# Two-layer hybrid model with experts: expert numbers made earlier in the sort, down weights loaded in rows of 8192 B, identity products put into six waits of TensorE

## The diff under test

Three things are changed. The expert of each item, and with it `ctl`, is made by a function of its own that runs as piece 3 of the sort; the pieces that fill `item_pos` and `item_gate` move one piece back. The down weights of the feed-forward and of the experts are loaded so that a partition gets two neighbouring rows of the matrix, 8192 B in one row of the transfer, where it got two rows of 4096 B that lie apart; the transposes of the hidden values read every second column to fit, and in the half item a group of products reads two units. `keep_warm` puts 14, 20, 14, 10, 14 and 16 products of the identity with itself at six places of TensorE's program.

```diff
--- before.py
+++ after.py
@@ -143,6 +143,13 @@
     def rows(w, r0, n):
         return w[r0:r0 + n, :].rearrange("(k p) n -> p k n", p=P)
 
+    def row_pairs(w, r0, n):
+
+        return w[r0:r0 + n, :].rearrange("(b p i) n -> p b i n", p=P, i=2)
+
+    def every_second(block):
+        return block.rearrange("p (n i) -> p i n", i=2)
+
     source = {}
     for c in range(2):
         for n, w in (("k", attn_wk), ("q", attn_wq), ("v", attn_wv)):
@@ -154,11 +161,12 @@
         source[f"pg{c}"] = columns(ple_w_gate[0], c * CHUNK, CHUNK)
     source["pp"] = rows(ple_w_proj[0], 0, DP)
     FSTEPS = -(-FF // CHUNK)
+    pair_rows = [f"d{j}" for j in range(FSTEPS)]
     fwidth = [min(CHUNK, FF - j * CHUNK) for j in range(FSTEPS)]
     for j, w in enumerate(fwidth):
         source[f"g{j}"] = columns(ffn_w_gate[0], j * CHUNK, w)
         source[f"u{j}"] = columns(ffn_w_up[0], j * CHUNK, w)
-        source[f"d{j}"] = rows(ffn_w_down[0], j * CHUNK, w)
+        source[f"d{j}"] = row_pairs(ffn_w_down[0], j * CHUNK, w)
 
     with ExitStack() as ctx:
         def sb(name, shape, dt=F32):
@@ -311,7 +319,7 @@
         @block.sync
         def _(sp):
             def load_unit(s, half, src):
-                n = src.shape[1] * src.shape[2]
+                n = math.prod(src.shape[1:])
                 dst = raw[:, s, half * UNIT:half * UNIT + n].rearrange("p (k n) -> p k n", k=src.shape[1])
                 sp.dma_start(dst, src).then_inc(landed[s][half], 16)
 
@@ -330,6 +338,10 @@
                         sp.dma_start(dst, w[0, 4 * c:4 * c + 4].rearrange("n c d -> c n d")).then_inc(landed[s][0], 16)
                     return
                 src = source[name]
+                if name in pair_rows:
+                    for i in range(len(unit_of[name])):
+                        load_unit(s, i, src[:, i].rearrange("p i n -> p (i n)").unsqueeze(1))
+                    return
                 k = src.shape[1] // len(unit_of[name])
                 for i in range(len(unit_of[name])):
                     if name == "o1":
@@ -363,9 +375,8 @@
                         if kind == "d":
 
                             r = step * 2 * CHUNK
-                            both = moe_w_down[0][one, r:r + 2 * w, :].rearrange("e (c r) n -> (e c) r n", c=2)
-                            b = (2 * q + half) * P
-                            src = both[:, b:b + P, :].rearrange("c p n -> p c n")
+                            r += half * w + q * 2 * P
+                            src = moe_w_down[0][one, r:r + 2 * P, :].rearrange("e (p i) n -> p e (i n)", i=2)
                         else:
                             m = moe_w_gate if kind == "g" else moe_w_up
                             n = UNIT // (2 * w)
@@ -563,7 +574,8 @@
                     for t in range(tbs):
                         pe.wait_ge(hid_ready, tbs * j + (t + 1) + done)
                         for c in range(w // P):
-                            tr = pe.transpose(bank(g_banks[t][0], c * P, P), hid_at(t)[:, c * P:(c + 1) * P], ident[:])
+                            pair = every_second(hid_at(t)[:, (c // 2) * 2 * P:(c // 2 + 1) * 2 * P])
+                            tr = pe.transpose(bank(g_banks[t][0], c * P, P), pair[:, c % 2, :], ident[:])
                         tr.then_inc(hT_psum, 1)
 
             def down(j, us_of, base, th, tl, tbs, acc, steps, width):
@@ -621,6 +633,13 @@
             pe.wait_ge(x_in1, 16)
             turn(res, lambda half: None, 0, xT_psum)
 
+            def keep_warm(b, n):
+
+                for i in range(n):
+                    pe.matmul(bank(b, 0, P), ident[:], ident[:], start=True, stop=True)
+
+            keep_warm(6, 14)
+
             def turn_rows():
 
                 pe.wait_ge(prm_ready, 1)
@@ -772,6 +791,8 @@
             embedding(0, unit_of, 0, 2, added(4))
 
 
+            pe.wait_ge(gate_ready, 2)
+            keep_warm(4, 20)
             turn(xn, lambda half: pe.wait_ge(xn_ready, TB * (half + 1)), 4, xT_psum)
             transposed_project("x0", [bank(c, 0, SEQ) for c in range(4)], fresh=normed(3))
             transposed_project("x1", [bank(4 + c, 0, SEQ) for c in range(4)])
@@ -803,6 +824,7 @@
             pe.wait_ge(gelu_ready, 1)
             transposed_project("y1", [bank(4 + c, 0, SEQ) for c in range(4)])
             pe.wait_ge(sig_ready, 2)
+            keep_warm(0, 14)
             for c in range(2):
 
                 project(unit_of[f"ro{c}"], 0, "rows", D, xh[:, 4 * c:4 * c + 4, :], xl[:, 4 * c:4 * c + 4, :], TB,
@@ -827,6 +849,7 @@
             tr.then_inc(logits_ready, 1)
 
             chose = route[:, 4]
+            keep_warm(1, 10)
             pe.wait_ge(chosen, 1)
             pe.wait_ge(tri_ready, 1)
             pe.matmul(bank(6, 0, E), tri[:], chose[:, 0, :], start=True, stop=True)
@@ -902,10 +925,10 @@
                     if p == 1:
                         turn_sel(it)
                     pe.wait_ge(hid_ready, done + (p + 1))
-                    for j in range(2 * w // P):
-
-                        at = 2 * (j % (w // P)) + j // (w // P)
-                        tr = pe.transpose(bank(banks[0][at // 4], (at % 4) * P, P), m_hid[:, j * P:(j + 1) * P], ident[:])
+                    for at in range(2 * w // P):
+                        c = (at // 2 % 2) * w + (at // 4) * 2 * P
+                        tr = pe.transpose(bank(banks[0][at // 4], (at % 4) * P, P),
+                                          every_second(m_hid[:, c:c + 2 * P])[:, at % 2, :], ident[:])
                     tr.then_inc(hT_psum, 1)
                 gather(it + 1, HALF)
                 pe.wait_ge(hTh_ready, done + WIDE)
@@ -940,16 +963,18 @@
                         mm.then_inc(unit_used, 1)
 
                 def down_half(p):
-                    blocks = half_width[p] // P
-                    for i, u in enumerate(moe_unit["d", p]):
-                        w_in = landed_unit(u)
-                        for n in range(2):
-                            for t in range(2):
-                                mm = pe.matmul(ps[t * HALF:(t + 1) * HALF, moe_acc[0][n], :],
-                                               hT_half[:, i, t * HALF:(t + 1) * HALF],
-                                               w_in[:, t * D + n * BANK:t * D + (n + 1) * BANK],
-                                               start=(p == 0 and i == 0), stop=(p == WIDE - 1 and i == blocks - 1))
-                        mm.then_inc(unit_used, 1)
+                    units = moe_unit["d", p]
+                    for q in range(len(units) // 2):
+                        w_in = [landed_unit(u) for u in units[2 * q:2 * q + 2]]
+                        for i in range(2):
+                            for n in range(2):
+                                for t in range(2):
+                                    mm = pe.matmul(ps[t * HALF:(t + 1) * HALF, moe_acc[0][n], :],
+                                                   hT_half[:, 2 * q + i, t * HALF:(t + 1) * HALF],
+                                                   w_in[t][:, i * D + n * BANK:i * D + (n + 1) * BANK],
+                                                   start=(p == 0 and q == 0 and i == 0),
+                                                   stop=(p == WIDE - 1 and q == len(units) // 2 - 1 and i == 1))
+                        mm.then_inc(unit_used, 2)
 
                 for p in range(WIDE):
                     b = p % 2
@@ -965,12 +990,14 @@
                         turn_sel(it)
                     pe.wait_ge(hid_ready, done + (p + 1))
                     for c in range(half_width[p] // P):
-                        tr = pe.transpose(bank(b, c * P, P), h_half[:, c * P:(c + 1) * P], ident[:])
+                        pair = every_second(h_half[:, (c // 2) * 2 * P:(c // 2 + 1) * 2 * P])
+                        tr = pe.transpose(bank(b, c * P, P), pair[:, c % 2, :], ident[:])
                     tr.then_inc(hT_psum, 1)
                 gather(it + 1)
                 pe.wait_ge(hTh_ready, done + WIDE)
                 down_half(WIDE - 1)
 
+            keep_warm(1, 14)
             gather(0)
             full_item(0)
             half_item(0)
@@ -982,6 +1009,7 @@
                 half_item(pair)
             items = 2 * pairs
 
+            keep_warm(0, 16)
             pe.wait_ge(gh_ready, 2 * items + 2)
             pe.wait_ge(gl_ready, 2 * pairs + 2)
             turn_embedding(1, 1)
@@ -1978,10 +2006,7 @@
                     link(dve.tensor_tensor(sort_tmp, place_of, entries(values[:, t]), ALU.mult))
                     link(dve.tensor_reduce(items[:, t, 0:ITEMS], sort_tmp.rearrange("p n q e -> p n (q e)"), AX.X, ALU.add))
 
-            def number_items():
-                dve.memset(item_pos[:, :, ITEMS:], -1.0)
-                dve.memset(item_gate[:, :, ITEMS:], 0.0)
-                link(dve.tensor_scalar(item_pos[:, :, 0:ITEMS], item_pos[:, :, 0:ITEMS], -1.0, None, ALU.add))
+            def number_experts():
```

(10 more changed lines are left out.)

## What the kernel has to compute

```python
def swiglu(xn, wg, wu, wd):
    return (jax.nn.silu(xn @ wg) * (xn @ wu)) @ wd
...
    top_vals, top_idx = lax.top_k(logits, TOP_K)
    gates = jax.nn.softmax(top_vals, axis=-1)
...
    def expert_block(args):
        xb, e = args
        hb = jax.nn.silu(xb @ w_gate[e]) * (xb @ w_up[e])
        return hb @ w_down[e]
...
    for i in range(DEPTH):
        j = i // 2
        hn = rmsnorm(h, ln_mix[i])
        if i % 2 == 0:
            h = h + diff_attention(hn, attn_wq[j], ...)
            h = h + swiglu(rmsnorm(h, ln_ffn[i]), ffn_w_gate[j], ffn_w_up[j], ffn_w_down[j])
        else:
            h = h + recurrent_block(hn, lru_w_in_x[j], ...)
            h = h + moe_swiglu(rmsnorm(h, ln_ffn[i]), moe_w_router[j], moe_w_gate[j],
                               moe_w_up[j], moe_w_down[j])
        h = h + per_layer_embedding(h, p[i], ln_ple[i], ple_w_proj[i], ple_w_gate[i])
    return rmsnorm(h, ln_final)
```

## The kernel as it stood

| | |
|---|---|
| median of 3 runs | 1424.24 us (1422.96 to 1424.26) |
| the profiled execution's own time | 1423.56 us |
| its span in the profile | 1421.8 us |
| granted TensorE clock, mean | 0.978 of full speed |
| TensorE busy | 1317.3 us, 93% |
| VectorE busy | 789.0 us, 55% |
| ScalarE busy | 679.8 us, 48% |
| bytes moved | 432.23 MB, mean 304 GB/s |

### Its profile

The page is one execution under the profiler, slowest core; times in us unless marked ns, Lnnn a source line. Parts: engine busy times, 40 slices in busy tenths (PEclk is TensorE's granted clock), DMA queues, the critical chain, the costliest instruction groups (busy, mean ns, idle before and its releaser), DMA issues.

```text
span 1421.8 us, 17035 instructions
## 1 busy us (share of the span) xinstructions
PE 1317.3 (93%) x6440; PEld 945.1 (66%) x6440; DVE 789.0 (55%) x782; ACT 679.8 (48%) x760; POOL 23.8 (2%) x26
## 2 busy tenths in 40 slices
PE   7998999999897799999899999899999989999976
PEld 6775788888796677763368873367873367883345
DVE  5564654545688688840078851078861058871035
ACT  5465633444586566630067740066750056760025
POOL 2100000000010000000000000000000000000000
PEclk9998999999998899999999999999999999999988
DMA  9510954442563489599999999999999999999960
GB/s 352 215 59 31 390 179 154 142 170 92 183 237 124 152 303 337 208 409 409 402 409 409 402 408 409 402 408 409 402 409 409 403 408 409 402 410 403 403 265 30
DMA packets 137611, 432.23 MB, mean 304 GB/s; under 512 B 7233, under 2 KB 11954, under 8 KB 137538
## 3 DMA queue, kind: packets, MB, share of 16 engines
q1 hardware_dynamic: 136658, 430.09, 78.4%
q10 hardware_dynamic: 720, 1.06, 0.2%
q0 software_dynamic: 160, 0.03, 0.0%
HBM read 430.11 MB, written 1.05 MB: 303 GB/s over the span
## 4 chain that ended last, share of the span: by engine, by line
PE 77%; DMA 9%; DVE 7%; ACT 4%; issue 2%; SPq 1%; POOL 0%; DVEq 0%; ACTq 0%
PE ps L507 18%; PE ps L497 18%; PE ps L499 17%; PE ps L937 12%; DMA raw<-in_moe_w_gate 4%; PE ps L948 2%; DMA raw<-in_moe_w_up 2%; DVE w_lo L1524 2%; DMA raw<-in_ple_w_gate 2%; PE ps L862 1%; PE ps L844 1%; PE ps L908 1%; PE ps L657 1%; SPq L316 1%; DMA raw<-in_moe_w_down 1%
## 5 line engine op out<-in xcount | busy, mean ns | idle before, releaser
L1524 DVE TENSOR_TENSOR w_lo<-raw,w_hi 128x2048 fp32r<-128x2048 f32 x170 | 382.3, 2286 | 25.4 <-ACT w_hi L1023 12.4
L1023 ACT ACTIVATE w_hi<-raw 128x2048 fp32r<-128x2048 f32 x171 | 326.0, 1918 | 101.0 <-PE ps L507 92.7
L497 PE MATMUL ps<-w_hi,xh 128*128 128x512 f32 (+1 forms) x864 | 341.4, 397 | 24.7 <-DVE xl L1529 7.0
L499 PE MATMUL ps<-w_hi,xl 128*128 128x512 f32 (+1 forms) x864 | 337.7, 392 | 0.0
L507 PE MATMUL ps<-w_lo,xh 128*128 128x512 f32 (+1 forms) x864 | 224.2, 391 | 8.6 <-DVE w_lo L1524 8.0
L497 PEld LDWEIGHTS ps<-w_hi,xh 128*128 128x128 f32 x864 | 165.8, 192 | 63.5 <-issue 24.6
L937 PE MATMUL ps<-raw,region 128*64 128x512 f32 (+1 forms) x1024 | 198.2, 541 | 6.5 <-DMA raw<-in_moe_w_up 4.5
L1513 DVE TENSOR_TENSOR w_lo<-raw,w_hi 128x2048 fp32r<-128x2048 f32 (+1 forms) x68 | 154.8, 2280 | 70.4 <-PE ps L507 51.1
L507 PEld LDWEIGHTS ps<-w_lo,xh 128*128 128x128 f32 x864 | 158.9, 189 | 49.4 <-DVE w_lo L1524 15.8
L499 PEld LDWEIGHTS ps<-w_hi,xl 128*128 128x128 f32 x864 | 166.0, 192 | 33.0
L1012 ACT ACTIVATE w_hi<-raw 128x2048 fp32r<-128x2048 f32 (+1 forms) x68 | 128.4, 1896 | 68.8 <-PE ps L507 63.5
(11 more groups left out here) (297 smaller groups left out, 1017.1 us busy)
## 6 DMA issues: line engine op xcount, KB each, us to landing
raw<-in_moe_w_gate SPq DMA_DIRECT2D x112, 1024.0 KB, 18.0
raw<-in_moe_w_up SPq DMA_DIRECT2D x112, 1024.0 KB, 17.9
raw<-in_moe_w_down SPq DMA_DIRECT2D x112, 1024.0 KB, 17.0
raw<-in_ffn_w_gate SPq DMA_DIRECT2D x11, 1024.0 KB, 7.4
raw<-in_ffn_w_up SPq DMA_DIRECT2D x11, 1024.0 KB, 7.4
raw<-in_ffn_w_down SPq DMA_DIRECT2D x11, 1024.0 KB, 7.1
raw<-in_ple_w_gate SPq DMA_DIRECT2D x8, 1024.0 KB, 10.6
raw<-in_attn_wk SPq DMA_DIRECT2D x4, 1024.0 KB, 12.1
```

What stands on the lines that cost most here:

```text
L497: pe.matmul(b, a_hi[:, k, t * P:(t + 1) * P], hi(u, off, w), start=(first and k == 0), stop=False, skip_group_check=True)
L499: pe.matmul(b, a_lo[:, k, t * P:(t + 1) * P], hi(u, off, w), start=False, stop=False, skip_group_check=True)
L1023: act.activation(w_hi[:, (U0 + u) % HI_RING, :], raw[:, s, off:off + UNIT], ACT.Copy).then_inc(hi_done, 1)
L1524: dve.tensor_tensor(w_lo[:, (U0 + u) % LO_RING, :], raw[:, s, off:off + UNIT], w_hi[:, (U0 + u) % HI_RING, :].bitcast(F32), ALU.subtract). ...
```

## Measured

New time over old: 0.9868, so faster.

The kernel after took 1405.47 us (median of 4 runs, 1404.08 to 1408.01) against 1424.03 us before: ratio 0.9868, 95% interval 0.9855 to 0.988. That is 18.6 us less, where 28 were forecast. The profiled execution took 1405.91 us, its span is 1404.1 us.

The account below looks back on a forecast made before the run. TensorE's order of work was taken to bound up to the experts' first item, weight loads from then to the last down weights; 1424 - 15 (early numbers) - 9 (identity products) - 4 (rows) = 1396 us, range 1387 to 1406.

Parts of the forecast that it names:

- its largest term: Load queue at item 1 of the experts: ids made earlier close a 17.5 us hole without transfers, 15 us counted.
- the 4 us counted for them: Down weights in rows of 8192 B: estimated 7 us over 98 down units, 4 counted since larger rows may be cut.
- 5.5 were forecast: Identity products in the five earlier places: 2 us each for the two worst, 0.5 to 1 for the other three.
- 19 were forecast: Stage of the items: 15 us from early expert numbers and 4 us from rows of 8192 B.
- 3.5 were forecast: Identity products in the last place, behind the items, where the clock granted was 0.52: 3.5 us.
- The step that failed: Loads of item 1: with the expert known at about 560 us, 15 of the hole's 17.5 us are gained.
- nothing behind gives them back: Slices behind the hole: every later one is bound by loads, so the 15 us gained stay gained.
- Forecast 9 us: Identity products at six places of TensorE: about 10 us at the low clock halve to 5 per stretch; sum 9 us.
- 0.07 us for each down unit: Down units: half of the 0.15 us difference between rows of 2048 and 4096 B, 7 us on 98 units.
- The doubt that large rows might be cut: Rows of 8192 B: a larger row may be cut anyway, so only 4 of the estimated 7 us were counted.
- The worst case that was named: Large rows cost 0.3 us on each of 112 down units, identity products delay ready work: about 1430 us; slower 0.02.

## Looking back

### Why the prediction was right in its direction and wrong in its largest term

**What was measured, and its main cause.** The change made the kernel 18.6 us faster (1424.03 to 1405.47 us), inside the range of 1387 to 1406 us, but half a microsecond from its upper end and 9.5 us above the 1396 us that were forecast. No single part carries the gain: the identity products alone gave 8.6 us, the early expert numbers alone 6.3 us, the rows of 8192 B alone 9.7 us. Taken out of the full change, the early numbers cost 5.7 us and the rows 5.0 us. What is missing against the forecast is the gain from the early numbers, 6 us for 15; that the total still fell into the range is partly luck, since the rows gave more than the 4 us counted for them. By stretches of the two traces, 3.7 us were won ahead of the last loads of the first item, where 5.5 were forecast, 7.9 in the stage of the items, where 19 were forecast, and 6.1 behind it, where 3.5 were forecast.

**The step that failed.** The prediction saw 17.5 us without transfers while the queue waited for the expert numbers, and took 15 of them as gained, since "nothing behind gives them back". The numbers did come 41 us sooner and the queue never waited for them again. But the loads of item 1 then waited for the ring, which holds 14 units of 1 MB. While item 0 runs, a place comes free when VectorE has split the unit in it, and the splits wait for TensorE, which needs 2.72 us at best for a unit, where a load needs 2.56. Once the ring is full of item 1, no load can go out before TensorE has read the first of its units, and that is not until item 0 is done at 624 us. From 570 to 640 us the queue waited 19.9 us for the expert numbers and 10.8 for VectorE's splits in the kernel before, and 40.6 for the splits in the kernel after. The bytes that had been moved from 480 us on, summed from the rates of stretches of 10 us, show how the lead is won and lost:

| moved since 480 us, MB | by 610 us | by 640 us | by 690 us |
|---|---|---|---|
| kernel before | 33.9 | 46.2 | 66.4 |
| early numbers alone | 38.2 | 47.7 | 67.9 |
| full change without the early numbers | 35.4 | 47.7 | 68.1 |
| full change | 39.3 | 49.1 | 69.6 |

Early numbers alone are 4.3 MB ahead at 610 us, 10.5 us of loads at 409 GB/s, and 1.5 MB, 3.7 us, at 640 and at 690 us. In the full change the lead that they give is 3.9 MB, then 1.4, then 1.5. What is left is a lead of about 3.7 us; by the times it is 6.3 and 5.7 us, with 2 us or more of uncertainty on each. Single traces scatter as much: the full change without its last sixteen identity products, which is the same program up to 1346 us, had moved 50.0 MB by 640 us and 70.5 by 690, a lead of 5.8 us over the full change without the early numbers. The stall can be read without sums: 222 GB/s at 620 to 630 us in the full change, 404 with the numbers late again. No kernel with a larger ring was run, so what more places would give is not shown.

The moved pieces of the sort also cost TensorE time. The last one now takes VectorE 2.18 us instead of 1.94, and TensorE's wait for the split behind it, which was 1.95 to 2.00 us in the four kernels with late numbers, is 2.19 to 2.22 us in the four with early numbers. In three of these four the clock fell behind that wait, and the stretch of item 0 between its last two groups of transposes took 26.8 us instead of 25.0; in the fourth it took 25.3. How often an execution has this is not known.

**A bound that was to be read beforehand.** In the kernel before, TensorE waited 17.2 us for loads in the whole stage of the items (10.8 for down, 4.5 for up, 1.9 for gate weights), with 21.7 us of waits for ScalarE and VectorE beside them, and was busy for most of the rest: 671 of 700 us from 650 us on, 96%. The prediction took 19 us from faster or earlier loads in this stage (15 and 4), more than TensorE had ever waited for them directly. That the loads ran at 402 to 410 GB/s was true; that TensorE was within a few per cent of binding as well could be read on the same page, whose line of TensorE shows 8 or 9 tenths in these slices. As a bound this is argued, not measured: waits for ScalarE hold waits for loads too, and while the stage became 7.9 us shorter, the direct waits fell by only 3.8 us and all idle time of TensorE by 5.4 (39.3 to 33.9). In the full change 13.4 us of these waits are left, and they have become rarer and longer (8 waits of up to 3.1 us for down weights, 18 of 0.6 before), since the half item now waits for two units at once.

**The identity products: right in their sum, in part by luck.** Forecast 9 us, measured 8.6 alone. In the kernel before, the granted clock of the stretches at 455 and 1372 us was 0.70 and 0.52, and products of 512 columns started 0.43 us apart; with the products in the waits they start 0.23 us apart. With these products alone the last down loads of item 0 go out 5.8 us sooner, where 5.5 were forecast (in the eight traces they start at 557.4 to 560.0 us with the products and at 563.6 to 565.5 without). But at the transposes of the hidden values in the last item's last step only 2.8 us of it are left (1356.50 us for 1359.30), and 4.8 us come behind them, where 3.5 were forecast. What the six groups together are worth beside the other two parts was not run. In the full change the last sixteen products give 2.4 us by the clock and cost 0.6 us, because they hold up a scatter that is ready. That TensorE falls to the low level, 1.2 of 2.4 GHz, after it stood still and rises while it works is what these rows show; the Trainium skill, page "TensorE: Matmul & The Clock Gate", Part 1, says that throttled is the default and that activity lifts it, and the trace agrees: after 6 us without work TensorE took 3.67 us for 16 transposes, and 1.97 us for the same after identity products.

**The rows: right in kind, too small in size.** Forecast: 0.07 us for each down unit, from the difference between rows of 2048 and 4096 B, 7 us, of which 4 were counted. The doubt that large rows might be cut was unfounded: 15,742 packets fewer. The rate from 640 to 1330 us rose from 406 to 409 GB/s with the rows added last (from 407 to 408 with the rows alone), which is 0.7% of 690 us, 5 us, and the rows were worth 5.0 us in the full change; the stage from the last down loads of item 0 to the last hidden transposes took 787.8 us with them and 792.7 without. The 9.7 us alone hold something more: they shortened the wait ahead of the last scatter from 5.9 to 2.8 us, because the last embedding weights came sooner. The other parts shorten the same wait (the early numbers alone to 4.5, the identity products alone to 0.75 us), so it is gained once and the three gains do not add up: 24.6 us in sum, 18.6 together. The shared wait itself is about 3 of the 6 us between them. From the last hidden transposes to the end, 62.5 us before, the rows alone save 5.1 us, the identity products alone 4.8 and the early numbers alone 1.7, 11.6 in sum, and the full change 6.1: this stretch is where gains are counted twice. In the stage before it the same traces show the opposite (1.9 us in sum, 7.9 together), and the trace of the rows alone is the slowest of its kernel, so how the 6 us come about in full stays open. The Trainium skill, page "DMA: Bandwidth & Descriptors", section "Why small descriptors are slow (HBM only)", gives a fixed overhead of about 3 cycles for each packet beside one cycle for 32 B; by that 8192 B take 259 cycles in one row and 262 in two, an estimate of 1.1% on a down unit or 0.03 us. The trace shows more, 0.7% on all units of which a third are down units, about 2%, and decides.

**The worst case that was named** (0.3 us more on each down unit, work held up by identity products, 1430 us) did not come, but both of its costs exist: the weight loads for the transposes of every second column take 209 ns instead of 140, and the last identity products hold up the scatter.

### What to carry to other kernels

A hole in the loads can give little more than what the engine that consumes them waits for loads behind it, directly or through the engines between; so sum those waits before you count the hole as gain. Here the direct waits were 17.2 us, 19 us were counted for earlier and faster loads together, and the hole gave 6 of its 15. If the producer runs ahead into a ring that only the consumer frees, an earlier start fills the ring and stops; what remains is the lead at the moment when the consumer turns to the new data, less the stall until it frees the first place. Gains of several parts that end at one and the same wait are not to be added.

### What the runs showed of the hardware that was not expected

Reading every second column as the stationary operand is not free. One row each of the kernel before and the kernel after, for the weight loads of the feed-forward's transposes (min, median and max ns):

```profile
L566 PEld LDWEIGHTS ps<-ident,region x44: 138/140/143, 174.4 to 332.4; 128*128 128x128 f32 x44
```

```profile
L578 PEld LDWEIGHTS ps<-ident,region x44: 196/209/219, 174.9 to 333.4; 128*128 128x128 f32 x44
```

It costs little here: from the first to the last of the 44 it is 158.0 us before and 158.5 us after. The Trainium skill, page "SBUF — State Buffer", section "Door 1: The DMA port swizzle", says that a stride within a line of 16 bytes, up to 4 values of float32, is free; for this load at a stride of two it was half as long again, and the measurement decides.

In the full change the clock fell behind a wait of 2.19 us of TensorE for VectorE, and the products behind it started 0.43 us apart until 598.4 us:

```profile
595.05 1.87 PE L518 MATMUL ps<-w_lo,xh 128*128 128x512 f32 x4 [2.19 <-DVE w_lo L1552]
596.73 0.63 PE L508 MATMUL ps<-w_hi,xh 128*128 128x512 f32 x1
597.15 0.63 PE L510 MATMUL ps<-w_hi,xl 128*128 128x512 f32 x1
```

The same wait in the full change without its last sixteen identity products, which come some 750 us later, let the clock stand:

```profile
595.09 1.21 PE L518 MATMUL ps<-w_lo,xh 128*128 128x512 f32 x4 [2.19 <-DVE w_lo L1551]
```

It fell as well in the kernel with the early numbers alone (2.22 us) and in the full change without the rows of 8192 B (2.22 us), and stood in the four kernels with late numbers (1.95 to 2.00 us). So the length of this one wait does not decide alone.
